# Hybrid mixer and mixture of experts on one core: the last stage's residual add shared between VectorE and GpSimd

**Profile.** How to read it: one execution, slowest core, us unless ns; L and a number is a source line. 1 busy time by engine, 2 the same in 40 slices (tenths; PEclk the granted TensorE clock), 3 DMA queues, 4 the chain that set the end, 5 groups by cost and what they waited for, 6 DMA issues and landing times.

```text
span 1279.6 us, 14405 instructions
## 1 busy us (share of the span) xinstructions
PE 1152.9 (90%) x5346; PEld 913.6 (71%) x5346; DVE 933.7 (73%) x970; ACT 685.5 (54%) x631; POOL 255.8 (20%) x185
## 2 busy tenths in 40 slices
PE   4899998999989887999969999999999999999940
PEld 1377765767456876788858888888888888888830
DVE  4847767332577866476669898888888888888838
ACT  3564554121222022233447778778787787777835
POOL 0000000000033420000011332333323333333100
PEclk9899998999999898999879999999999999999985
DMA  9703121333212002222499999999999999999637
GB/s 351 240 1 131 67 99 34 132 132 99 98 34 68 1 2 76 73 83 83 164 363 369 369 386 374 382 375 383 381 367 373 380 377 388 390 382 384 254 119 290
DMA packets 50807, 289.56 MB, mean 226 GB/s; under 512 B 11104, under 2 KB 11344, under 8 KB 38352
## 3 DMA queue, kind: packets, MB, share of 16 engines
q1 hardware_dynamic: 34864, 247.05, 50.5%
q0 software_dynamic: 14720, 37.77, 8.2%
q10 hardware_dynamic: 1184, 4.21, 0.8%
HBM read 280.57 MB, written 25.20 MB: 239 GB/s over the span
## 4 chain that ended last, share of the span: by engine, by line
PE 78%; DVE 12%; DMA 3%; ACT 3%; issue 2%; SPq 0%; POOL 0%; POOLq 0%; DVEq 0%; ACTq 0%
PE banks L1435 21%; PE banks L1437 20%; PE banks L1436 20%; PE banks L1548 4%; PE banks L1467 3%; PE banks L1705 2%; DVE buf L960 1%; PE banks L1414 1%; DMA buf<-in_consts 1%; PE banks L1625 1%; PE banks L1722 1%; DMA buf<-in_w_ada 1%; PE banks L1517 1%; DVE buf L1403 1%; PE banks L1524 1%
## 5 line engine op out<-in xcount | busy, mean ns | idle before, releaser
L1234 DVE TENSOR_TENSOR m_lo<-buf,w_hi 128x2048 fp32r<-128x2048 f32 x192 | 433.7, 2287 | 56.0 <-ACT w_hi L823 56.0
L823 ACT ACTIVATE w_hi<-buf 128x2048 fp32r<-128x2048 f32 x192 | 360.0, 1916 | 2.2 <-PE banks L1437 1.6
L1435 PE MATMUL banks<-w_hi,x_hi 128*128 128x512 f32 x512 | 203.4, 397 | 4.7 <-DVE x_lo L1324 4.7
L1437 PE MATMUL banks<-w_hi,x_lo 128*128 128x512 f32 x512 | 201.1, 393 | 0.0
L1436 PE MATMUL banks<-m_lo,x_hi 128*128 128x512 f32 x512 | 200.4, 391 | 0.0
L1435 PEld LDWEIGHTS banks<-w_hi,x_hi 128*128 128x128 f32 x512 | 97.3, 190 | 24.7 <-DVE x_lo L1324 5.3
L1437 PEld LDWEIGHTS banks<-w_hi,x_lo 128*128 128x128 f32 x512 | 96.7, 189 | 20.6
L1436 PEld LDWEIGHTS banks<-m_lo,x_hi 128*128 128x128 f32 x512 | 96.8, 189 | 19.5
L1435 PE MATMUL banks<-w_hi,g_hi 128*128 128x512 f32 x256 | 103.8, 406 | 1.9 <-DVE g_lo L1328 1.9
L1437 PE MATMUL banks<-h_hi,ring_lo 128*128 128x512 f32 x256 | 101.4, 396 | 0.0
L1437 PE MATMUL banks<-w_hi,g_lo 128*128 128x512 f32 x256 | 101.3, 396 | 0.0
(11 more groups left out here) (269 smaller groups left out, 2091.9 us busy)
## 6 DMA issues: line engine op xcount, KB each, us to landing
buf<-in_w SPq DMA_DIRECT2D x96, 2048.0 KB, 10.4
buf<-in_w_ada POOLq DMA_DIRECT2D x16, 1024.0 KB, 5.8
buf<-in_w_in SPq DMA_DIRECT2D x6, 2048.0 KB, 9.9
buf<-in_w_ada SPq DMA_DIRECT2D x4, 2048.0 KB, 20.9
buf<-y_rows SPq DMA_DIRECT2D x8, 1024.0 KB, 12.1
buf<-in_x_t SPq DMA_DIRECT2D x2, 2048.0 KB, 13.4
buf<-in_w_out SPq DMA_DIRECT2D x2, 2048.0 KB, 8.8
buf<-in_x SPq DMA_DIRECT2D x8, 512.0 KB, 3.3
```

The lines of the kernel that those rows point to most:

```text
L823: act.activation(w_hi[:, buf, :], m_raw[s][:, r, :], ACT.Copy).then_inc(hi_ready, 1)
L1234: dve.tensor_tensor(m_lo[s][:, r, :], m_raw[s][:, r, :], as32(w_hi[:, buf, :]), ALU.subtract).then_inc(lo_ready, 1)
L1435: mm(out_, xh, wh, start=first_, stop=False)
L1437: return mm(out_, xl, wh, start=False, stop=last_)
```

**Old kernel.**

| what | value |
|---|---|
| median of 3 runs | 1283.23 us (1281.54 to 1283.28) |
| the profiled execution's own time | 1281.4 us |
| its span in the trace | 1279.6 us |
| VectorE (DVE) busy in the whole span | 933.7 us, 73% |
| ScalarE (ACT) busy in the whole span | 685.5 us, 54% |
| GpSimd (POOL) busy in the whole span | 255.8 us, 20% |

**Task.**

```python
x = x + gt1 * rmsnorm(mix, g_post_mix[l])               # x1 in the kernel
h = rmsnorm(x, g_pre_ffn[l]) * (1.0 + sc2) + sh2
y = hier_moe(h.reshape(B * S, D), ...).reshape(B, S, D) # w0 * expert row + w1 * expert row, per token
x = x + gt2 * rmsnorm(y, g_post_ffn[l])
return x
```

**Change tried.** The adds of the tiles 1, 3, 5 and 7 are issued by GpSimd, which waits for the gate product of the tile. The store of an odd tile then waits for GpSimd's counter `pool_chain`, which stands at POOL_LINKS = 2 before. The adds of the even tiles stay on VectorE.

```diff
+POOL_LINKS = 2
...
+            for i in range(1, NT, 2):
+                pool.wait_ge(fin_g, i + 1)
+                y = y_pair[:, i, 0, :]
+                pool.tensor_tensor(y, y, x1[:, i, :], ALU.add).then_inc(pool_chain, 1)
...
             def store(i):
-                act.wait_ge(fin_o, i + 1)
+                if i % 2 == 0:
+                    act.wait_ge(fin_o, i // 2 + 1)
+                else:
+                    act.wait_ge(pool_chain, POOL_LINKS + i // 2 + 1)
                 act.dma_start(out[i * P:(i + 1) * P, :], y_pair[:, i, 0, :]).then_inc(o_sent, 16)
...
                 dve.scalar_tensor_tensor(y, y, rst[:, 2, i:i + 1], gate2, ALU.mult, ALU.mult).then_inc(fin_g, 1)
-                dve.wait_ge(fin_g, i + 1)
-                dve.tensor_tensor(y, y, x1[:, i, :], ALU.add).then_inc(fin_o, 1)
+                if i % 2 == 0:
+                    dve.wait_ge(fin_g, i + 1)
+                    dve.tensor_tensor(y, y, x1[:, i, :], ALU.add).then_inc(fin_o, 1)
```

**After the run.** About level: a run takes 0.5% more time than it did.

| kernel | median, us | ratio to the kernel before, 95% interval |
|---|---|---|
| before | 1281.78 (1281.43 to 1283.28, 5 runs) | |
| changed | 1287.98 (1287.71 to 1290.02, 5 runs) | 1.005 (1.0036 to 1.0065) |

The change costs 6.2 us by the medians. All ratios in this document leave out executions in a second, slower state of the chip; there was one, of the kernel before, with 1383.71 us at a mean granted clock of 0.82 instead of 0.95. The profiled execution of the changed kernel took 1289.99 us, with a span of 1288.2 us. About 2.2 us of its distance to the profile of before arose ahead of the last stage, which the change does not touch: the first load of `y_rows` was issued at 1240.15 instead of 1237.99 us. Executions of either kernel scatter by about that much, so I count all times of the last stage from that load.

What follows compares the result with a forecast made beforehand. A ring through GpSimd's add and ScalarE's in-order queue bounds the last stage: 21.0 us instead of 23.23, 2.2 us less; the last add gives back 1.1 us, net about 1.1 us: 1282.1 us, between 1280.3 and 1284.4 us.

Steps and rivals of the forecast that it cites:

- the likeliest case of the sum: Last stage: 2.2 us less before the last add, 1.1 us given back; 1282.1 us, chance 0.77 of within 0.2%.
- GpSimd's add at 2.35 us: Last stage: each add moved to GpSimd takes 2.35 us, as its same-shape product did, instead of 1.23 us on VectorE.
- From the gate product of tile 1 to the start of the last add: Last-stage stretch, 23.23 us before; forecast 2 x 6.95 + 5.8 + 1.32 = 21.0 us, 2.2 us less.
- The last add on the path: End of the last stage: tile 7's add on GpSimd costs 2.35 instead of 1.23 us, giving back 1.1 us.
- The ring through ScalarE's in-order list: Last stage, odd tile to odd tile: ScalarE's store waits for GpSimd's add, delaying later tiles; 6.95 us per two tiles.
- The last ring: Last stage, tile 5 to 7: the same loop through GpSimd and ScalarE without first-row scaling, 5.8 us.
- The way named for a slower kernel: Last stage: GpSimd's four adds take 3.3 us each beside VectorE's traffic; end 2.7 us later, 1285.9 us.

**Why the prediction was wrong.**

The forecast was 1282.1 us, in a range of 1280.3 to 1284.4 us. It stood 1.1 us below 1283.23 us, the median of the three runs of the kernel before that were then at hand. Measured were 1287.98 us, 6.2 us above the 1281.78 us of the kernel before in five runs, a ratio of 1.005 (1.0036 to 1.0065). Moving half of the residual adds to GpSimd costs time for two reasons of similar size, and neither stood in the likeliest case of the sum: GpSimd's adds and VectorE's gate products took turns (4.1 us missed), and GpSimd's closing drain came out behind the last add (3.2 us missed).

**GpSimd and VectorE took turns (4.1 us missed).** The prediction took GpSimd's add at 2.35 us and left VectorE's own instructions unchanged beside it. The add alone is right: the last one, with VectorE idle, took 2.34 us. But beside VectorE it took 3.31 us, and the gate product of three even tiles, behind it, took 3.17 instead of 1.28 us. For two tiles VectorE saved one add with its hand-off, 1.3 us (7.70 to 6.4 us, an estimate from the starts of its rows), and lost 1.9 us, so it needed 8.33 us instead of 7.70. From the gate product of tile 1 to the start of the last add the prediction expected 21.0 us instead of 23.23; it took 25.14 us (1254.40 to 1279.54 us). When one input of each VectorE instruction of the stage was moved to PSUM, so that it read at most one tile from SBUF, and GpSimd kept its adds, both durations went back (2.35 and 1.29 us), that stretch took 20.98 us (1253.64 to 1274.62 us), and the kernel took 1283.33 us, a ratio of 1.001 (0.9997 to 1.0023). The same operands in the kernel before, with all adds on VectorE, changed nothing: 1281.6 us, 0.9995 (0.9978 to 1.0012). Had the two merely shared a rate, both would have been stretched; but the one that came first kept its time, as VectorE's product of 1.28 us did beside GpSimd's add of 3.31 us. The Trainium skill says the same in "SBUF — State Buffer", section "Who interferes with whom": a VectorE instruction with two SBUF inputs contends with a GpSimd instruction that reads SBUF, and the second to issue is blocked until the first is done. This case's rows agree, in both directions: GpSimd's add ended 2.2 us after VectorE's product did, and VectorE's next product ended 1.08 us after GpSimd's add.

This could have been read before. In the mixer of the kernel before, one line of VectorE has the same product twice, first with GpSimd idle and then just behind a GpSimd product. VectorE's part of that timeline:

```profile
390.89 0.69 DVE L1061 TENSOR_TENSOR buf<-buf,buf 128x512 f32<-128x512 f32 x1
...
413.89 2.68 DVE L1061 TENSOR_TENSOR buf<-buf,buf 128x512 f32<-128x512 f32 x1
```

GpSimd's part, in the second stretch:

```profile
413.68 2.34 POOL L558 TENSOR_TENSOR buf<-buf,buf 128x1024 f32<-128x1024 f32 x1 [0.70 <-PE banks L1548]
```

VectorE's product of 0.69 us was given 2.68 us, and ended 0.55 us after GpSimd's, which came first and kept its 2.34 us. The prediction took the mean of GpSimd's row and did not ask what VectorE did at its side.

**GpSimd's closing drain (3.2 us missed).** The prediction let the kernel end as before behind the last add, and named nothing that GpSimd does after it. GpSimd ends its list with a drain of 6.03 us. Before, it was done with it by 1245 us, long before the end; now it follows the last add, and from the end of that add to the end of the program it took 6.3 instead of 3.1 us. With the last add alone back on VectorE the kernel took 1283.58 us, ratio 1.0012 (0.9999 to 1.0025): 4.4 us less than the changed kernel, of which 1.1 us is the add itself. With nothing but a wait of GpSimd for the last add put into the kernel before, the time rose from 1281.53 to 1284.59 us, 1.0022 (1.0012 to 1.0033), and a clear of one column behind that wait gave 1284.58 us. The cost hangs on when GpSimd reaches its end, not on what it has done.

**The last add on the path.** That it would take 1.1 us more (2.34 for 1.23 us) was right.

**The ring through ScalarE's in-order list.** The prediction made this ring (gate product, GpSimd's add, store's issue, scaling, square and root, reciprocal) the new limit, at 6.95 us for two tiles. The sum itself was good: once GpSimd and VectorE no longer excluded each other, two tiles took 6.88 us. (The last ring, without the scaling, was put at 5.8 us, where the terms named give 5.9; it took 5.84 us there.) But in the changed kernel it was not the limit. VectorE had next to no idle time after its first tiles, and with the stores issued by SyncE, so that ScalarE waited for no add, the kernel took 1287.9 us, ratio 1.0038 (1.0023 to 1.0054) to the kernel before, much as the changed kernel.

**The way named for a slower kernel.** It let each of GpSimd's four adds take 3.3 us, slowed by VectorE's traffic, on the ring through ScalarE, and came to 1285.9 us. The 3.31 us were measured for three of the four adds, so the size of this term was met. But the path was not the one named: the time went over VectorE, which was held up itself, the last add was not slowed, and the drain was not in it.

The sum, corrected: the forecast of -1.1 us, plus 4.1 us for taking turns (25.14 against 21.0 us), plus 3.2 us for the drain, is +6.2 us, as the medians say. The 6.4 us of the two profiles hold another 0.2 us between the first load and the gate product of tile 1, ahead of GpSimd's first add.

No run has both cures at once. As an estimate, 35.0 us from the first load to the last add, as with the operands in PSUM, 1.23 us for that add on VectorE and a tail of 3.1 us make 39.3 us, against 41.6 us for the same stretches before. Sharing the adds might thus gain some 2 us, which is not shown.

**What to carry to other kernels.**

Before moving elementwise work from a full VectorE to an idle GpSimd, look at the timeline for places where both already run, and compare VectorE's rows there with the same rows when GpSimd is idle: here two instructions with two SBUF inputs each ran one after the other, so the move saved 1.3 us and cost 1.9 us for each pair of tiles. With one of the two operands in PSUM that ended, and by itself this cost nothing measurable (0.9978 to 1.0012 in the kernel before). And let GpSimd reach the end of its list early: work at the very end of a kernel is worth more on an engine whose drain is short, and even a wait there can add 3 us.

**What I had not expected of the hardware.**

- GpSimd's closing drain takes 6.03 us whatever came before it: with a scatter just done, with a wait of some 38 us before it, and 6.05 us counted from the end of an add. VectorE's was 1.26 us beside its last add, ScalarE's 0.15 us, SyncE's 0.01 us.
- The recorded start of an instruction that is held up lies ahead of its real work: three gate products show 3.17 us for work of 1.28 us, and busy time rises with it: from the first load of the last stage on VectorE was busy for 31.25 us where it had been 30.51, though four adds were taken from it.
- The delay runs both ways within a few microseconds: VectorE's product kept its 1.28 us and GpSimd's add became 3.31 us, then the next product of VectorE paid 1.9 us for the same add.
